# Retention heads: one bank for both state groups' sample cross products, the sample scores as one split product, and one sample tile at the group norm

**Profiler page.** One profiled execution on the slowest core, in us unless ns is written; L12 is line 12 of the kernel. 1 busy time (PEld: TensorE's weight loads), 2 busy tenths in 40 slices (PEclk: granted clock), 3 DMA queues, 4 the chain that ended last, 5 costly groups with the idle time before them and its releaser, 6 DMA issues. The chain is left out here.

```text
span 1791.9 us, 26962 instructions
## 1 busy us (share of the span) xinstructions
PE 1777.5 (99%) x10852; PEld 1655.6 (92%) x10852; DVE 1294.9 (72%) x1704; ACT 652.3 (36%) x1110; POOL 545.0 (30%) x357
## 2 busy tenths in 40 slices
PE   9999999999999999999999999999999999999997
PEld 8989899898999999999997979798988989899896
DVE  7958485678788787776257776777867968485676
ACT  5425243243545454544106050514224325242343
POOL 2324232242232222121341323232243324233231
PEclk9999999999999999999999999999999999999999
DMA  7442423335443343422764948576963452324223
GB/s 273 130 141 71 140 73 130 126 98 177 147 148 127 113 135 98 143 87 92 269 235 140 335 171 304 203 278 220 346 252 139 130 152 85 130 79 133 91 86 106
DMA packets 87530, 283.65 MB, mean 158 GB/s; under 512 B 8688, under 2 KB 9072, under 8 KB 87152
## 3 DMA queue, kind: packets, MB, share of 16 engines
q1 hardware_dynamic: 47664, 171.79, 29.3%
q10 hardware_dynamic: 25200, 57.19, 9.0%
q0 software_dynamic: 14544, 52.96, 8.7%
HBM read 240.68 MB, written 42.28 MB: 158 GB/s over the span
## 5 line engine op out<-in xcount | busy, mean ns | idle before, releaser
L833 PE MATMUL ps<-th,wql 128*128 128x320 f32 x1136 | 351.4, 309 | 0.0
L833 PE MATMUL ps<-th,wqh 128*128 128x320 f32 x1136 | 351.2, 309 | 0.0
L833 PE MATMUL ps<-tl,wqh 128*128 128x320 f32 x1136 | 350.6, 309 | 0.0
L732 POOL TENSOR_TENSOR wl<-raw,wh 128x1024 fp32r<-128x1024 f32 x100 | 257.6, 2577 | 104.9 <-DMA wh<-in_weights 69.7
L1406 ACT ACTIVATE pu<-ps 128x320 f32<-128x320 f32 x213 | 93.3, 438 | 520.8 <-PE ps L833 520.7
L1850 DVE TENSOR_TENSOR wql<-qraw,wqh 128x512 fp32r<-128x512 f32 x213 | 260.9, 1225 | 17.3 <-ACT wqh L1406 17.1
L833 PE MATMUL ps<-xl,wqh 128*128 128x320 f32 x852 | 263.0, 309 | 0.0
L833 PE MATMUL ps<-xh,wqh 128*128 128x320 f32 x852 | 262.9, 309 | 0.0
L833 PE MATMUL ps<-xh,wql 128*128 128x320 f32 x852 | 262.8, 308 | 0.0
L745 POOL TENSOR_TENSOR quad_s<-qraw 128x512 f32<-128x512 f32 x71 | 94.0, 1324 | 476.5 <-DVE wql L1850 431.1
L1850 DVE TENSOR_TENSOR wql<-quad_s,wqh 128x512 fp32r<-128x512 f32 (+1 forms) x213 | 195.3, 917 | 44.8 <-ACT wqh L1406 44.1
(11 more groups left out here) (227 smaller groups left out, 3466.2 us busy)
## 6 DMA issues: line engine op xcount, KB each, us to landing
qraw<-in_quads SPq DMA_DIRECT2D x142, 512.0 KB, 3.6
raw<-in_weights SPq DMA_DIRECT2D x103, 512.0 KB, 3.8
wh<-in_weights POOLq DMA_DIRECT2D x94, 512.0 KB, 5.7
state<-in_state_ret ACTq DMA_DIRECT2D x32, 512.0 KB, 6.2
out_ret_sample<-state ACTq DMA_DIRECT2D x32, 512.0 KB, 4.4
state<-in_state_ret SPq DMA_DIRECT2D x16, 512.0 KB, 5.4
qk_scratch<-ctp SPq DMA_DIRECT2D x8, 640.0 KB, 5.6
swish_scratch<-ctp SPq DMA_DIRECT2D x6, 640.0 KB, 3.0
```

Source lines behind the costliest of these rows:

```text
L732: pool.tensor_tensor(w_lo(r), w_raw(r), w_hi(r).bitcast(f32), ALU.subtract).then_inc(chunk_split, 1)
L833: ins = nc.tensor.matmul(out, lhs, rhs, start=start, stop=stop, skip_group_check=adds)
```

**Timings so far.**

| what | value |
|---|---|
| time, median of 3 runs | 1793.78 us (1793.74 to 1794.19) |
| span of the profiled execution | 1791.9 us |
| PE busy | 1777.5 us, 99% |
| DVE busy | 1294.9 us, 72% |
| ACT busy | 652.3 us, 36% |
| all named waits of PE | 5.9 us, none longer than 1.5 us |
| `ps<-state,qx` matmuls, 4 heads | x128 (two records each), from 954.3 to 1253.9 us |
| `ps<-vs,sc` matmuls, 4 heads | x64 (two records each) |
| transposes of `on`, 4 heads | x96 |
| first output product of head 0 (`ps<-ogh,wl`) | starts at 983.19 us |

**Reference program.**

```python
def retention_block(q, k, v, S, lg):
    ...
    scores = jnp.einsum('blhd,bmhd->bhlm', q, k) * decay[None]
    intra = jnp.einsum('bhlm,bmhe->blhe', scores, v)
    cross_dec = jnp.exp(lg[None, :] * (idx[:, None] + 1.0))
    cross = jnp.einsum('blhd,bhde->blhe', q, S) * cross_dec[None, :, :, None]
    ...
    return intra + cross, S_new

# in mixer, 4 heads of dk 256, dv 512
o = (o - mu) * lax.rsqrt(var + GN_EPS)          # per frame and head
y_ret = (o * jax.nn.silu(g)) @ w_ret_br
```

**Patch.**

- Group 0 is now the even streams and group 1 the odd ones; `qx` holds a zero-padded copy for each group, so `cross(1)` accumulates into the bank that `cross(0)` wrote, and the eight streams share one sample tile of 128 real rows.
- The scores within the streams are split as the prompt's are, and multiply the split values in one `mm3` after the wait for the split scores (`head_wait`), in place of eight pairs of narrow f32 matmuls over a copy `vs` of the values.
- `cross(1)` moves ahead of the transposes of the prompt's tiles. The first norm handles four tiles and the second the one sample tile; the sample tile has four transposes and one bank instead of eight and two.
- The load of the swish tiles also waits for the first intra bank.

```diff
@@ -392,12 +392,11 @@
         kh, kl = hm.take("kh", [128, 2, NT], f32r), hm.take("kl", [128, 2, NT], f32r)
         om = Region(og_at)
         ogh, ogl = om.take("ogh", [128, 4, NT], f32r), om.take("ogl", [128, 4, NT], f32r)
-        qx = hm.take("qx", [128, 2, 144])
+        qx = hm.take("qx", [128, 4, 128])
         gate_r = Region(xh_at).take("gate_r", [128, KT, NT])
         mix = Region(xl_at).take("mix", [128, KT, NT])
         vh_at = hm.at
         vh, vl = hm.take("vh", [128, PT, DV], f32r), hm.take("vl", [128, PT, DV], f32r)
-        vs = hm.take("vs", [128, DV])
         kd, on5 = Region(hm.at).take("kd", [128, TT, DK]), hm.take("on5", [128, DV])
         sp = hm.take("sp", [128, 2, DV])
         knh, knl = hm.take("knh", [128, PT, DK], f32r), hm.take("knl", [128, PT, DK], f32r)
@@ -408,13 +407,13 @@
         SC0 = [0, 512, 896, 1152, 1280]
         rot_at = hm.at
         ogt = Region(hm.at).take("ogt", [128, 1280])
-        sc = hm.take("sc", [128, 1424])
+        sc = hm.take("sc", [128, 1408])
         rot = Region(rot_at).take("rot", [128, 2, NT])
-        on = Region(hm.at).take("on", [128, 5, DV])
+        on = Region(hm.at).take("on", [128, PT, DV])
         qkr = Region(hm.at)
         q_raw, k_raw = qkr.take("q_raw", [128, 2, NT]), qkr.take("k_raw", [128, 2, NT])
         hm.level_with(vh_at)
-        sch, scl = hm.take("sch", [128, 1280], f32r), hm.take("scl", [128, 1280], f32r)
+        sch, scl = hm.take("sch", [128, 1408], f32r), hm.take("scl", [128, 1408], f32r)
         rope = Region(hm.at).take("rope", [128, 2, NT])
         sk = Region(og_at)
         k4 = [sk.take(n, [128, DK], f32r) for n in ("k4h", "k4l")]
@@ -524,7 +523,7 @@
             return a["y_prompt"][t * 128:(t + 1) * 128, :] if t < PT else a["y_sample"]
 
         def dram_state(t, group, slot, i):
-            return a[t][4 * group + slot, bass.ds(i, 1)].rearrange("o (k p) e -> p (o k) e", p=128)
+            return a[t][2 * slot + group, bass.ds(i, 1)].rearrange("o (k p) e -> p (o k) e", p=128)
 
         def pair(b):
 
@@ -539,20 +538,20 @@
         def gated_parts(n):
 
 
-            dp, pt = (n // 2, n % 2) if n < 4 else (n - 4, None)
-            dvs = slice(2 * dp, 2 * dp + 2)
             if n < 4:
+                dp, pt = n // 2, n % 2
+                dvs = slice(2 * dp, 2 * dp + 2)
+
                 def part(t):
                     return t[:, dvs, 256 * pt:256 * pt + 256].rearrange("p k (t r) -> p t k r", t=2)
                 tmp = ogt[:, 512 * pt:512 * pt + 512].rearrange("p (t k r) -> p t k r", t=2, k=2)
                 return part(ogh), part(ogl), tmp, part(sg)
-            at = 1024 if n == 4 else 0
-            return (ogh[:, dvs, NP:NT], ogl[:, dvs, NP:NT],
-                    ogt[:, at:at + 256].rearrange("p (k r) -> p k r", k=2), sg[:, dvs, NP:NT])
-
-
-        U_V, U_K, U_SC, U_O0, U_OP, U_G, U_T = 0, 5, 10, 14, 15, 19, 21
-        U_O1, U_SP, U_T5, U_S1A, U_OUT, U_S1B, U_S0 = 25, 26, 28, 30, 34, 38, 54
+            return ogh[:, :, NP:NT], ogl[:, :, NP:NT], four(ogt[:, 0:512]), sg[:, :, NP:NT]
+
+
+        U_V, U_K, U_SC, U_O0, U_OP, U_G = 0, 5, 10, 14, 15, 19
+        U_O1, U_T, U_SP, U_T5, U_S1A, U_OUT, U_S1B, U_S0 = 22, 23, 27, 29, 30, 34, 38, 54
+        assert U_O1 == U_O0 + 8
         assert U_S0 == U_S1B + 4 + 2 * KT - 4
         assert U_S0 + 8 == HEAD_BANKS
 
@@ -673,6 +672,7 @@
                 for slot in range(4):
                     sync.dma_start(state[:, slot, :].rearrange("p (k e) -> p k e", k=2),
                                    dram_state("state_ret", 1, slot, i)).then_inc(state_in[slot], 16)
+                sync.wait_ge(psum_full, HEADS_BANKS + i * HEAD_BANKS + U_OP + 1)
                 sync.wait_ge(packed, i * 24 + 12)
                 sync.dma_start(sg[:, 0:SWISH_TILES, :], a["swish"][i]).then_inc(swish_in, 16)
 
@@ -1281,7 +1281,7 @@
                     for d in range(2):
                         b = bank()
                         last = mm(ps[:, b, :], km[:, bb, d * 128:(d + 1) * 128],
-                                  vp[:, (4 * group + bb) // 2, :], True, True)
+                                  vp[:, bb, :], True, True)
                     last.then_inc(psum_full, 2)
 
             def cross(group, i):
@@ -1292,15 +1292,11 @@
                     pe.wait_ge(state_in[bb], i * 48 + 16 * (group + 1))
                 for d in range(2):
                     for bb in range(4):
-                        s = 16 * (4 * group + bb)
-                        mm(ps[32 * bb:32 * bb + 32, b, :], qx[:, d, s:s + 32], cols(d, DV, state[:, bb, :]),
-                           d == 0, False)
-                if group == 0:
-                    pe.wait_ge(psum_free, bk(U_O0 - (U_O0 + 1)))
-                for bb in range(4):
-                    s = SC0[4] + 16 * (4 * group + bb)
-                    last = mm(ps[32 * bb:32 * bb + 32, b, :], sc[:, s:s + 32], vs[:, :], False, True)
-                last.then_inc(psum_full, 1)
+                        rows = slice(32 * bb, 32 * bb + 32)
+                        last = mm(ps[rows, b, :], qx[:, 2 * group + d, rows], cols(d, DV, state[:, bb, :]),
+                                  (group, d) == (0, 0), (group, d) == (1, 1))
+                last.then_inc(psum_full, 1 + group)
+                return b
 
             def head(i):
                 u0 = bk.at
@@ -1319,8 +1315,10 @@
                     if j != 3:
                         last.then_inc(psum_full, 1)
                 assert bk.at - u0 == U_O0
-                cross(0, i)
+                samples = cross(0, i)
                 head_wait()
+                c = slice(SC0[4], SC0[4] + 128)
+                mm3(ps[:, samples, :], (sch[:, c], scl[:, c]), (v4[0][:, :], v4[1][:, :]), False, False, True)
                 for t in range(PT):
                     b = bank()
                     for j in range(t + 1):
@@ -1330,14 +1328,15 @@
                     last.then_inc(psum_full, 1)
                 assert bk.at - u0 == U_G
                 unit_of_chunk()
-                assert bk.at - u0 == U_T
+                bk.add()
+                assert bk.at - u0 == U_O1
+                assert cross(1, i) == samples
 
 
                 pe.wait_ge(psum_free, u0 + U_G)
                 for dp in range(2):
                     for t in range(0, PT, 2):
-                        transposed([cols(2 * dp + k, 128, on[:, 1 + t + n, :]) for n in range(2) for k in range(2)])
-                cross(1, i)
+                        transposed([cols(2 * dp + k, 128, on[:, t + n, :]) for n in range(2) for k in range(2)])
                 assert bk.at - u0 == U_SP
                 for d in range(2):
                     b = bank()
@@ -1347,9 +1346,8 @@
                                    j == 0, j == PT - 1)
                     last.then_inc(psum_full, 1)
                 assert bk.at - u0 == U_T5
-                pe.wait_ge(psum_free, u0 + U_O1 + 1)
-                for dp in range(2):
-                    transposed([cols(2 * dp + k, 128, o) for k in range(2) for o in (on[:, 0, :], on5[:, :])])
+                pe.wait_ge(psum_free, u0 + U_SP)
+                transposed([cols(k, 128, on5[:, :]) for k in range(4)])
                 assert bk.at - u0 == U_S1A
                 state_products(1, (0, 1))
                 assert bk.at - u0 == U_OUT
@@ -1674,9 +1672,8 @@
             def masked_keys(group):
 
                 for bb in range(4):
-                    st = 4 * group + bb
-                    copy(km[:, bb, :], kp[:, st // 2, :].bitcast(f32),
-                         scale=odd_even[:, st % 2:st % 2 + 1]).then_inc(keys_masked, 1)
+                    copy(km[:, bb, :], kp[:, bb, :].bitcast(f32),
+                         scale=odd_even[:, group:group + 1]).then_inc(keys_masked, 1)
 
             def state_store(i, group, slots, use):
 
@@ -1704,7 +1701,6 @@
                 for t in range(TT):
                     b = full()
                     result(copy(vh[:, t, :] if t < PT else v4[0][:, :], ps[:, b, :]))
-                result(copy(vs[:, :], ps[:, b, :]))
                 act.wait_ge(table_in, i * 16 + 16)
                 if i:
                     act.wait_ge(sp_out, i * 16)
@@ -1719,7 +1715,7 @@
                 pack(kp, 0, k4[0])
                 pack(kp, 1, k4[0])
                 pack(kp, 2, k4[1])
-                roots(0, 5)
+                roots(0, PT)
                 bk.add(U_G - U_SC)
 
                 def gate(half):
@@ -1741,9 +1737,8 @@
                 roots(5, 6)
                 act.wait_ge(packed, i * 24 + 24)
                 masked_keys(1)
-                bk.add(U_T5 - U_O1)
-                for n in range(4, 6):
-                    gated_hi(n)
+                bk.add(U_T5 - U_G - 2 - 4)
+                gated_hi(4)
                 state_store(i, 1, (0, 1), u0 + U_S1A)
                 act.wait_ge(psum_free, u0 + U_T5)
                 act.dma_start(a["ret_prompt"][bass.ds(i, 1)].rearrange("o (k p) e -> p (o k) e", p=128),
@@ -2073,8 +2068,12 @@
 
```

(45 more changed lines are left out.)

**Outcome.** New time over old: 1.0015, so close to no change.

The changed kernel takes 1796.6 us (median of 21 runs, 1795.55 to 1797.11) against 1793.89 us before (1793.12 to 1795.66): ratio 1.0015, interval 1.0009 to 1.0021. It is 2.7 us slower, within the 0.2% that was forecast as likeliest, although TensorE (PE) has less to do. The profiled execution took 1794.7 us in its span, 2.8 more than before.

The account below looks back on a forecast made before the run. PE, busy 99% of the span, was taken to bound the kernel. Its 7 us of removed work was expected to become waiting, with output products 0.3 us later a head, about 1 us in all: 1794.7 us, range 1790 to 1798.5.

Parts of the forecast that it names:

- the 0.2% that was forecast as likeliest: Whole kernel: time within 0.2% of the kernel before, chance 0.57; faster by more 0.22, slower by more 0.21.
- PE bounds the kernel, and the removed work is worth 1.7 us a head: PE in each head: narrow score matmuls and four transposes removed, three split matmuls added, net 1.7 us if PE never waits.
- A new wait of 0.2 us for the split scores: After the first cross product: PE wants the split scores at 956.07, but their split takes about 0.25 us longer.
- The second cross product, moved ahead of the transposes: Before the transposes: the cross product, about 1.74 us, makes DVE's gating start near 973.35 instead of 972.11.
- The later gating misses the GpSimd operation: DVE between gating and norm: the later start should avoid about 0.9 us of stretch beside GpSimd, which ran to 974.6.
- The sample norm ends near 981.55 us and PE waits 1.3 us: At the sample transposes: PE arrives by 980.2 instead of 981.28; the norm ends near 981.55, not 981.23; wait 1.3 us.
- The first output product is 0.3 us later a head: Behind the norm: two copies (1.28 us) and one gating operation (0.69 us) put it at about 983.5, against 983.19.
- The strongest other side, 1787 us: Heads: the gating chain has less delay than summed and PE keeps most of the removed 1.7 us a head.
- The prediction's first premise: Whole kernel: PE is busy 99% of the span, so only PE work removed, or new waits of PE, count.

**Why the prediction was right, and where its sizes were off.**

The main cause: moving the second cross product ahead of the transposes delays the chain gating, sample norm, sample transposes, for which PE now waits 1.79 us in each head, 7.2 us in all. With the old order put back in the changed kernel, and everything else of the change kept, the time was 1792.88 us instead of 1796.6, the same as before within the interval (ratio 0.9993, 0.9984 to 1.0003). With the move made alone in the old kernel it was 1800.79 us, 7.0 us more than before.

- **PE bounds the kernel, and the removed work is worth 1.7 us a head, 7 us in all.** Right as to the work. With the sample norm left out, the changed kernel took 1789.02 us, 4.8 us less than the old one; the old PE had no idle row in the heads, so nearly all of this comes from its own work. In head 0 of that run the first output product came 27.88 us after the first cross product, 0.98 less than in the old kernel, and two waits still stood inside: 0.3 us for the split scores, and 0.37 us before the output product (1.43 us from the start of the state products ahead of it, against 1.06 in the old kernel). Together that is 1.7 us, an estimate from these rows. In the change itself none of it reaches the end.
- **A new wait of 0.2 us for the split scores.** Right in kind, 0.1 us short. The split ended at 956.31 us, PE could have used it at about 956.05 and began at 956.37, so it was 0.3 us. The prompt's products then began 0.13 us later than before, so the narrow products taken out of this place brought nothing.
- **The second cross product, moved ahead of the transposes, makes gating start near 973.35 us instead of 972.11.** Right in kind, 0.38 us short: it started at 973.73. The cross product started at 971.11, where the transposes had started at 971.04, and took 1.85 us to the start of the transposes, not 1.74; gating followed that start by 0.77 us, where the sum left 0.57. DVE idled 1.55 us ahead of it.
- **The later gating misses the GpSimd operation that stretched a split of DVE's to 1.59 us.** Nearly. The sum let that operation end at 974.60 us as before, but it ended at 975.44 us: a weight load that GpSimd issues just ahead of it was released 0.85 us later. The split, begun at 975.19, took 0.81 us, 0.78 less than before. From the start of gating to the end of the norm it was 8.41 us, with 8.2 forecast and 9.12 before.
- **The sample norm ends near 981.55 us and PE waits 1.3 us.** This is the term that was mis-sized: the norm ended at 982.14 us and PE waited 1.79 us. Of the 0.59 us, 0.38 are the late start of gating and 0.21 the stretch from there to the norm. PE was ready for the transposes at 980.41 us, 0.2 later than forecast, which took a part of the wait back.
- **The first output product is 0.3 us later a head, about 1 us in all.** The mechanism held, through the two copies and the gating behind the norm, but the size was 0.87 us by the distance from the first cross product (29.73 against 28.86 us). Four times that is 3.5 us, of which 2.8 were left at the end of the span. Hence 1796.6 us where 1794.7 was forecast, still inside 1790 to 1798.5, and slower by 0.15%, inside the 0.2%.
- **The strongest other side, 1787 us, had PE keeping the gain of the removed work.** It would have needed DVE's chain to be ahead of PE. With the old order restored PE still waited 0.90 us a head for the norm and 0.25 us for the bank that the sample tile's gating frees, and the distance to the first output product was 28.87 us against 28.86 in the old kernel. That distance was already set by DVE before the change, though no idle time of PE showed it: the sample norm ended at 981.23 us and the transposes started at 981.28; the last gating operation ended at 983.09 us and the first output product started at 983.19. The same 0.05 to 0.06 us and 0.10 to 0.11 us stand at these places in every trace in which PE visibly waited there. The two paths were of nearly equal length, which is why less PE work, on its own, gained nothing in the heads. The prediction's first premise, that only PE's own work and new waits count, does not name this tie; its sum came out with the right sign because it followed DVE's path through to the output product.

**What to carry to other kernels.**

An engine that shows no idle time can still be tied with another one's chain: compare the end of the last operation that frees its buffer with its own next start, before counting removed work as time. When a block is moved ahead of the operation that feeds a second engine, count its length onto that engine's whole chain (here 1.85 us of TensorE work delayed gating by 1.62 us and the norm by 0.91, and cost 3.7 us over four heads). If a sum has several engines handing over to one another, small terms add up: gating's start was missed by 0.07 us in the block's start, 0.11 in its length and 0.20 at the hand-over.

**What the runs showed of the hardware.**

A VectorE (DVE) split with both inputs in SBUF, the on-chip working memory (`ogl<-ogt,ogh`, usually 0.68 us), ended 0.55 or 0.56 us after the GpSimd (POOL) subtraction beside it in all four heads of four kernels. GpSimd in head 0, first before the change, then after it:

```profile
972.21 2.39 POOL L732 TENSOR_TENSOR wl<-raw,wh 128x1024 fp32r<-128x1024 f32 x1
```

```profile
973.05 2.39 POOL L732 TENSOR_TENSOR wl<-raw,wh 128x1024 fp32r<-128x1024 f32 x1
```

With the old order put back in the changed kernel it starts at 971.72. The three end at 974.60, 975.44 and 974.11 us; the splits end at 975.15, 976.00 and 974.67, and lasted 1.59, 0.81 and 1.59 us. The fourth kernel is the changed one with the sample norm left out: GpSimd ended at 975.49 us, the split at 976.05. The multiplications that read PSUM (`ogt<-ps,sg`) ran beside the same GpSimd operation at their usual pace. With the order moved alone in the old kernel GpSimd was done at 974.90 us, before the split began at 975.55, and the split took 0.69 us. The start was not varied by itself, so this is an agreement of rows and no experiment. The Trainium skill, page "SBUF — State Buffer", section "Who interferes with whom", has the rule for it: a VectorE instruction with two SBUF inputs contends with a GpSimd one that reads SBUF. By the same page of the Trainium skill, section "Summary: rules for kernel authors", the one that issues second is blocked until the first finishes. These rows agree, with 0.55 or 0.56 us after GpSimd's end each time. The later start of gating so gave back 0.78 us a head of the 1.62 us by which gating had been delayed.
